# GpSimd issues the nine copies of old rows behind the forget terms' and the page products' work

**Profiler page.** The page is one execution under the profiler, slowest core; times in us unless marked ns, Lnnn a source line. Parts: engine busy times, 40 slices in busy tenths (PEclk is TensorE's granted clock), DMA queues, the critical chain, the costliest instruction groups (busy, mean ns, idle before and its releaser), DMA issues.

```text
span 238.6 us, 3715 instructions; the slowest of 8 cores (232.0 to 238.6 us)
## 1 busy us (share of the span) xinstructions
PE 224.4 (94%) x1388; PEld 170.4 (71%) x1388; DVE 166.9 (70%) x298; ACT 129.8 (54%) x195; POOL 49.0 (21%) x68
## 2 busy tenths in 40 slices
PE   7699999969999999989999999998899999999993
PEld 6479949915699598869969978975567265565673
DVE  0598996996734752673465958757997349999895
ACT  3697559504802734362454239528486339788361
POOL 2032376023840003846700000000000003000000
PEclk9999999965999999999999999999995899999999
DMA  4989989947996894799997999995754797993001
GB/s 86 281 208 249 292 252 251 260 123 205 304 204 168 200 298 147 190 308 230 201 183 223 251 333 322 326 345 181 256 165 185 233 372 197 272 274 103 3 0 45
DMA packets 17846, 52.06 MB, mean 218 GB/s; under 512 B 4905, under 2 KB 5165, under 8 KB 17684
## 3 DMA queue, kind: packets, MB, share of 16 engines
q1 hardware_dynamic: 14836, 43.12, 61.4%
q0 software_dynamic: 2704, 8.67, 16.1%
q10 hardware_dynamic: 288, 0.04, 0.1%
HBM read 50.82 MB, written 3.35 MB: 227 GB/s over the span
## 4 chain that ended last, share of the span: by engine, by line
PE 62%; DVE 18%; ACT 4%; issue 3%; DVEq 0%; ACTq 0%
PE pj L669 47%; DVE w_lo L1231 8%; PE tr L922 2%; PE tr L1030 2%; ACT w_hi L1049 2%; PE sc L880 2%; PE tr L857 1%; PE tr L869 1%; PE sc L882 1%; DVE probT L1386 1%; PE tr L903 1%; ACT merged L1105 1%; PE sc L893 1%; DVE prob L1379 1%; PE pj L693 1%
## 5 line engine op out<-in xcount | busy, mean ns | idle before, releaser
L1231 DVE TENSOR_TENSOR w_lo<-w_raw,w_hi 128x1024 fp32r<-128x1024 f32 x75 | 90.9, 1236 | 24.5 <-ACT w_hi L1049 24.2
L1049 ACT ACTIVATE w_hi<-w_raw 128x1024 fp32r<-128x1024 f32 x75 | 76.9, 1052 | 30.4 <-PE pj L669 20.9
L669 PE MATMUL pj<-h_hi,w_hi 128*128 128x258 f32 (+2 forms) x224 | 64.9, 290 | 0.6 <-DVE w_lo L1261 0.6
L669 PE MATMUL pj<-h_hi,w_lo 128*128 128x258 f32 (+2 forms) x224 | 63.1, 282 | 0.0
L669 PE MATMUL pj<-h_lo,w_hi 128*128 128x258 f32 (+2 forms) x224 | 62.8, 280 | 0.0
L669 PEld LDWEIGHTS pj<-h_hi,w_hi 128*128 128x128 f32 x224 | 42.4, 189 | 2.0 <-issue 0.9
L669 PEld LDWEIGHTS pj<-h_lo,w_hi 128*128 128x128 f32 x224 | 42.6, 190 | 0.5 <-issue 0.5
L669 PEld LDWEIGHTS pj<-h_hi,w_lo 128*128 128x128 f32 x224 | 42.5, 190 | 0.0
L669 PE MATMUL pj<-w_hi,h_hi 128*66 128x512 f32 x72 | 30.0, 417 | 0.4 <-DVE w_lo L1231 0.4
L669 PE MATMUL pj<-w_lo,h_hi 128*66 128x512 f32 x72 | 29.4, 408 | 0.0
L669 PE MATMUL pj<-w_hi,h_lo 128*66 128x512 f32 x72 | 29.3, 407 | 0.0
(11 more groups left out here) (306 smaller groups left out, 329.0 us busy)
## 6 DMA issues: line engine op xcount, KB each, us to landing
w_raw<-in_w SPq DMA_DIRECT2D x75, 512.0 KB, 7.3
xT<-in_xT SPq DMA_DIRECT2D x8, 257.0 KB, 8.1
out_buf<-in_buf POOLq DMA_DIRECT2D x6, 256.0 KB, 8.8
curve<-curve_dram POOLq DMA_DIRECT2D x6, 128.0 KB, 7.2
out_buf<-in_buf POOLq DMA_DIRECT2D x3, 254.0 KB, 8.1
toep<-gen_dram POOLq DMA_DIRECT2D x4, 176.0 KB, 12.7
w_raw<-in_w SPq DMA_DIRECT2D x2, 256.0 KB, 7.3
kv_buf<-in_buf POOLq DMA_DIRECT2D x2, 256.0 KB, 7.6
```

The costliest lines, as they stand in the source:

```text
L669: ins = mm(out, lhs[a], rhs[b], start=first and i == 0, stop=last and i == 2)
L1049: af(hi_of(n)[:, :], raw(n)[:, :], ACT.Copy).then_inc(S["hi"], 1)
L1231: V.tensor_tensor(lo_of(n)[:, :], raw(n)[:, :], hi_of(n)[:, :].bitcast(F32), ALU.subtract).then_inc(S["lo_v"], 1)
```

**Starting point.**

| | before |
|---|---|
| median of 3 runs | 240.84 us (239.97, 240.84, 249.01) |
| the profiled execution's own time | 240.41 us |
| its span, slowest core (core 5) | 238.6 us |
| spans of cores 0 to 7 | 236.1, 237.2, 234.0, 236.2, 233.4, 238.6, 232.0, 235.8 us |
| TensorE busy | 224.4 us (94%) |
| VectorE, ScalarE, GpSimd busy | 166.9, 129.8, 49.0 us |
| moved by DMA | 52.06 MB, 218 GB/s on average |
| a copy of old rows, issue to landing | 6.3 to 16.5 us, median 8.7 us |

**Computes.**

```python
def dilated_sample(q, k_new, v_new, bufs, rel_bias):
    for g in range(B_GROUPS):
        buf = bufs[g]
        ext = jnp.concatenate([buf, jnp.stack([k_new[:, :, g], v_new[:, :, g]], axis=2)], axis=1)
        ...                                   # attention over ext
        new_bufs.append(ext[:, T:])           # T = 1
```

**Change tried.** The places in GpSimd's program at which the nine copies are issued. Before, one copy is issued at each of the first nine stages of `SHARED`: three ahead of `curves`, four behind it, one behind `bias_rows` and ahead of the page products, one between the page products and the buffer products. After, four are issued at VA1 (behind `curves`), KA2, VA2 and KA3, two behind the page products and three behind the buffer products. What is copied stays the same.

```diff
-                if s in SHARED and copies:
+                if s in ("VA1", "KA2", "VA2", "KA3"):
                     copy_rows(*copies.pop(0))
                 if s == "qbcA":
                     pool.wait_ge(S["qbc"], 32)
                     pool.wait_ge(S["gather"], 16 * PAGES)
                     for p in range(PAGES):
                         G.tensor_tensor(kv_past[:, p, 0:AW], kv_past[:, p, 0:AW], q_bc[:, 0:AW], ALU.mult).then_inc(S["qprod"], 1)
+                    copy_rows(*copies.pop(0))
+                    copy_rows(*copies.pop(0))
                 if s == "qbcB":
                     pool.wait_ge(S["bufs"], 16 * BG)
                     for g in range(BG):
                         r = SLOTS[g]
                         G.tensor_tensor(kv_buf[0:r, g, 0:BO], kv_buf[0:r, g, 0:BO], q_bc[0:r, AW + g * BO:AW + (g + 1) * BO], ALU.mult).then_inc(S["qprod"], 1)
+                    while copies:
+                        copy_rows(*copies.pop(0))
```

**Forecast.** TensorE, busy for 94% of the span, was taken to set the pace. About 1 us of added delay on the slowest core, less early savings, gave 240.8 + 1.0 - 0.3 = 241.5 us, range 239.0 to 244.8.

**Outcome.** New time over old: 1.0171, so slower.

| | before | after |
|---|---|---|
| median of 10 runs, side by side | 241.11 us | 245.72 us |
| ratio, 95% interval | | 1.0171 [1.0118, 1.0223] |
| slowest core of the profiled execution | 238.6 us (core 5) | 246.4 us (core 3) |
| TensorE busy on it | 224.4 us | 226.8 us |
| a copy of old rows, issue to landing (median) | 8.7 us | 10.8 us |

The change costs 1.7%. The profiled execution of the kernel after took 248.16 us, more than the median, so a second profile of the same kernel (an execution of 240.87 us) is read beside it further down, and sizes are taken from both.

A forecast was written before the change was run, and what follows sets the result against it.

The forecast's parts named there:

- The three early copies give at most 0.5 us back: At 38 to 48 us: removing three copies may shorten TensorE's 2.3 us wait before the first scores, at most 0.5 us.
- Three more copies delay the stretch from 114 to 127 us by about 3 us: Between 114 and 127 us, already full: three added copies, 0.75 MB at 200 to 240 GB/s, take about 3 us.
- The slowest core covers 2 us of the delay, the others have up to 2.5 us in hand, and 1 us is left: Probabilities' copy, 129.9 us: core 5 covers some 2 us, core 0 nothing but is 2.5 us shorter; about 1 us left.
- A wait costs its own length: Unstated in the sum: the delay left over near 130 us adds only itself, about 1 us, on the slowest core.
- The total, 241.5 us with a range to 244.8: Whole kernel: 240.8 + 1.0 - 0.3 = 241.5 us, range 239.0 to 244.8; within 2% 0.83, slower by over 2% 0.12.
- The strongest way to a faster end, early weights and a clock that stays up, 237 us: Query stage: weights land sooner, 2.3 us wait shrinks about 1 us, clock stays upper: 237 us; over 2% faster 0.05.

**Why the prediction was wrong: the right stretch and sign, too small a price.**

The main cause of the 1.7%: five copies leave GpSimd between 108 and 121 us, where before one left there and one at 99 to 104 us, just when a weight tile is queued behind the slow stores of mixer A's keys and values. On the cores that wait, ScalarE begins to split that tile 19 to 24 us after its issue (17 to 21 us before). VectorE's subtraction for it holds up the copy of mixer A's transposed probabilities that follows in VectorE's program, TensorE stands idle up to 5.2 us, and its clock then falls to the lower level. Held back to 160 us, the same five copies left the kernel 1.0% faster than before (ratio 0.9899). Without the stores (and without the weight queue's wait for their landing), five copies against two made 0.2% (0.9983 against 0.9961) instead of 1.7%.

Times of the "late split" below are the start of ScalarE's split of that tile, counted from mixer A's last scores on the same core. Wherever TensorE waited for the probabilities, it waited for what this start exceeded 16.0 us by.

- *The three early copies give at most 0.5 us back.* Nothing speaks against it. With these three alone moved to 160 us the ratio was 1.0031 [0.9974, 1.0087], which leaves room for 0.6 us at most. TensorE's wait before the first scores, 2.3 us before, was 2.2 us on the slowest core after.
- *Three more copies delay the stretch from 114 to 127 us by about 3 us.* Right stretch; the size came out on one core only. On core 5 the late split started at 14.4 us before, and at 17.8 and 17.7 us in the two profiles after. But core 5 had one of the earliest; averaged over the eight cores it went from 15.9 us to 18.0 and 17.3 us, so the agreement on core 5 is in part luck. The estimate was bytes over throughput, and that is not all: without the stores the same bytes delay no split. The Trainium skill, "DMA: Bandwidth & Descriptors", section "Queues, rings and completion order", says that each DMA engine takes turns between the queues that have work and takes a queue's own descriptors in ring order. The trace agrees with the second part: on the slowest core of the second profile the tile, issued 3.2 us behind the last store, landed 3.8 us behind it, 22.5 us after its issue. For the turns the packets show what came of them: from 110 to 128 us the copies went from 0.47 to 0.99 and 1.24 MB per core, and the weight tiles from 2.34 to 1.58 and 1.69 MB.
- *The slowest core covers 2 us of the delay, the others have up to 2.5 us in hand, and 1 us is left.* This is the first step that failed. The cover was about right: core 5 had 16.0 - 14.4 = 1.6 us. But I took one delay for all cores. The late splits scatter (11.5 to 21.2 us in the two profiles, 14.4 to 17.6 us before), six and seven of the eight cores now wait where four did, and the metric takes the worst: 5.2 us in the first profile and 3.5 us in the second.
- *A wait costs its own length.* This was in the sum without being said, and it is the second step that failed. I had used the clock only for the way to a faster end. On the core that waited 5.2 us the stretch from mixer A's last scores to mixer B's first grew by 10.0 us; the other 4.8 us are work at a granted clock of 0.71, 0.50 and 0.94 in the three stretches of 6 us from 134 us on. On the core that waited 3.5 us it grew by 6.8 us, at 0.79 and 0.65. The Trainium skill, "TensorE: Matmul & The Clock Gate", Part 1, says that a gate sets TensorE's clock by how busy it has been of late; the rows agree, full clock before the idle time and half of it after (1.00 up to 134 us and 0.50 from 140 to 146 us on the first of these cores).
- *The total, 241.5 us with a range to 244.8.* It was 245.72 us, 4.6 us over the kernel before instead of the forecast 0.7. The sum also built on a core that this stretch did not hold up: core 5, the slowest before, had no wait in it and spent 194.3 us of its 238.6 us elsewhere (187.6 to 192.9 us on the others). The slowest cores after are others, with 54.3 and 51.1 us in the stretch, where the longest before was 47.7 us.
- *The strongest way to a faster end, early weights and a clock that stays up, 237 us.* It did not happen: with the early copies alone moved the time did not change.

What stays open: the run without the stores also took away the weight queue's wait for their landing, and the two were not tried apart. The wait can't have held the late tile itself, which SyncE issues ahead of it (on the slowest core of the second profile at 105.55 us, while the wait ended at 124.3 us); what it costs by holding the tiles after that one is not known. And the kernel with all five at 160 us is 1.0% faster than before while the one with two of them late is not (1.0002); that the two late copies are what the kernel before still pays fits this, and was not tested by itself.

**What to carry to other kernels.**

A transfer that nobody waits for still has a place where it costs nothing and a place where it costs most: look for the stretch where another queue holds a needed transfer behind a slow one, and keep free traffic out of it. Price a delay on the worst core, not on the one that was slowest before, and add to a wait of TensorE the work that may follow at the lower clock: here a wait of 3.5 us cost 6.8 us, and one of 5.2 us cost 10.0 us. An in-order engine passes a late input on to everything behind it, here from a weight tile to the probabilities.

**What the runs showed of the hardware that was not expected.**

- The second of two stores of 132 KB in rows of 264 bytes took 14.5 to 24.8 us to land in a busy stretch (20 to 21 us on average, before and after). SyncE needed 2.0 to 8.1 us to issue the 512 KB weight tile behind them, against 0.33 us without the stores, and on the cores that waited the tile's split began 19 to 24 us after that issue started, where the median tile lands in 6.6 to 7.3 us.
- Of two cores that both waited 1.3 us for the probabilities, one ran the next 6 us at a granted clock of 1.00 and one at 0.72 (cores 2 and 1 of the second profile): idle times of the same length cost a core little or much.
- The DMA share reads 0.92 to 1.20 at 112 to 219 GB/s and 1.00 at 311 to 313 GB/s: a full share does not tell how many bytes moved.
